# Taking the constant products out of TensorE's waits in a two-block transformer

**Profile.** How to read it: one execution, slowest core, us unless ns; L and a number is a source line. 1 busy time by engine, 2 the same in 40 slices (tenths; PEclk the granted TensorE clock), 3 DMA queues, 4 the chain that set the end, 5 groups by cost and what they waited for, 6 DMA issues and landing times.

```text
span 2668.2 us, 32292 instructions
## 1 busy us (share of the span) xinstructions
PE 2479.8 (93%) x12361; PEld 1999.3 (75%) x12361; DVE 1984.7 (74%) x2252; ACT 1393.8 (52%) x1534; POOL 20.2 (1%) x29
## 2 busy tenths in 40 slices
PE   7997899986978999999999999998899999989998
PEld 3746688864567888888888888886777887868887
DVE  6887886766767898888988898987675553775554
ACT  2404343432236777777777777765444443553543
POOL 0000000000100000000000000000000000000000
PEclk9998899988979999999999999999999999989999
DMA  9462367842336999999999999995123553503452
GB/s 297 155 188 84 122 252 254 283 130 65 126 111 231 353 365 356 364 356 361 358 350 384 364 362 351 369 356 180 65 64 111 177 187 105 190 1 111 158 188 80
DMA packets 274341, 598.11 MB, mean 224 GB/s; under 512 B 28721, under 2 KB 37247, under 8 KB 273025
## 3 DMA queue, kind: packets, MB, share of 16 engines
q1 hardware_dynamic: 252144, 580.30, 61.2%
q10 hardware_dynamic: 22034, 15.67, 2.2%
HBM read 594.87 MB, written 1.06 MB: 223 GB/s over the span
## 4 chain that ended last, share of the span: by engine, by line
PE 82%; DVE 10%; issue 3%; ACT 2%; DMA 2%; ACTq 0%; DVEq 0%; POOLq 0%
PE PS L225 78%; PE PS L247 4%; DMA MOD<-in_s_b_im 1%; DVE H L181 1%; DVE WF L181 1%; DVE AR L181 1%; DVE SMALL L192 1%; DVE MOD L181 1%; ACT WH L217 1%; DVE HF L181 1%; ACT AR L217 1%; DMA RG<-in_moe_w_gate 0%; DVE WF L210 0%; DVE WL L181 0%; DMA ROWS<-in_w_mla_ukv 0%
## 5 line engine op out<-in xcount | busy, mean ns | idle before, releaser
L181 DVE TENSOR_TENSOR WL<-RG,WH 128x1024 fp32r<-128x1024 f32 (+1 forms) x558 | 913.7, 1645 | 415.7 <-ACT WH L217 414.5
L217 ACT ACTIVATE WH<-RG 128x1024 fp32r<-128x1024 f32 (+1 forms) x558 | 779.5, 1401 | 642.9 <-PE PS L225 617.1
L225 PE MATMUL PS<-WH,HTR 128*128 128x512 f32 (+2 forms) x2856 | 832.4, 390 | 31.5 <-DVE HTR L181 12.9
L225 PEld LDWEIGHTS PS<-WH,HTR 128*128 128x128 f32 x2856 | 537.8, 190 | 142.7 <-DVE HTR L181 11.5
L225 PE MATMUL PS<-WL,HTR 128*128 128x512 f32 (+2 forms) x1428 | 496.8, 386 | 0.0
L225 PE MATMUL PS<-WH,ATR 128*128 128x512 f32 x1624 | 455.4, 392 | 7.2 <-DVE ATR L181 7.2
L225 PEld LDWEIGHTS PS<-WH,ATR 128*128 128x128 f32 x1624 | 304.9, 189 | 70.4 <-DVE WL L181 4.9
L225 PE MATMUL PS<-MW,HTR 128*128 128x512 f32 x1332 | 326.7, 394 | 0.2 <-DVE MW L181 0.2
L225 PEld LDWEIGHTS PS<-WL,HTR 128*128 128x128 f32 x1428 | 271.5, 190 | 53.1 <-issue 1.2
L225 PEld LDWEIGHTS PS<-MW,HTR 128*128 128x128 f32 x1332 | 245.9, 188 | 50.0 <-DVE MW L181 0.8
L181 DVE TENSOR_TENSOR MW<-RG,MW 128x2048 fp32r<-128x2048 f32 x112 | 256.0, 2286 | 14.1 <-ACT MW L217 14.0
(11 more groups left out here) (230 smaller groups left out, 1966.5 us busy)
## 6 DMA issues: line engine op xcount, KB each, us to landing
RG<-in_moe_w_gate SPq DMA_DIRECT2D x112, 1024.0 KB, 6.4
RG<-in_moe_w_up SPq DMA_DIRECT2D x112, 1024.0 KB, 6.6
RG<-in_moe_w_down SPq DMA_DIRECT2D x112, 1024.0 KB, 6.9
RG<-in_w_ff SPq DMA_DIRECT2D x64, 1024.0 KB, 5.1
RG<-in_mod_w SPq DMA_DIRECT2D x48, 1024.0 KB, 5.3
RG<-in_w_in SPq DMA_DIRECT2D x34, 1024.0 KB, 7.0
RG<-in_w_out SPq DMA_DIRECT2D x16, 1024.0 KB, 5.0
RG<-in_ffn_w_gate SPq DMA_DIRECT2D x14, 1024.0 KB, 5.3
```

The source lines that it names most:

```text
L181: return self.did(lambda: self.e.tensor_tensor(o, a, b, op))
L217: return self.did(lambda: self.e.activation(o, a, f, bias=bias, scale=scale))
L225: return self.did(lambda: self.e.matmul(o, l, r, start=start, stop=stop))
```

**Starting point.**

- median of 3 runs: 2669.0 us (2667.55 to 2674.15)
- the profiled execution's own time: 2670.04 us
- its span in the profile: 2668.2 us
- mean granted clock of TensorE: 0.964 of full speed
- PE busy: 2479.8 us (93%)
- DVE busy: 1984.7 us (74%)
- ACT busy: 1393.8 us (52%)
- the chain that ended last: PE 82%, DVE 10%, issue 3%, ACT 2%

**Reference program.**

```python
for layer in range(DEPTH):               # DEPTH = 2, second block
    h = rms_norm(x, mix_norm_g)
    q, k, v, ... = split(h @ w_in)       # inputs of three attention kinds
    o = concat(diff_attention(...), stick_breaking(...), latent_attention(...))
    x = x + o @ w_out
    x = x + memory_attention(rms_norm(x, ...), mem, ..., w_q, w_kv, w_o)
    x = x + ff(rms_norm(x, ...))         # w_ff1, then w_ff2, width 4096
```

**Patch.** All calls of `idle` go, and with them the function, the strand `w` with its letters, and `lend` and `keep` at their places of call. Nothing else in any engine's order is changed.

```diff
-    def idle(self, room, kc, n):
-        for _ in range(n):
-            self.mm(room, kc[:, 0:128], kc[:, 128:256], True, True)
...
-    ("second0", "pe"): "kkcxxkxkkkbkdkxxxkkxkkxxxxkxxxxxcxxxxxcxxcxcxkcxcdxddxxxbbdwccwwbcbdcwwwwccwcwdwwwwbdcbccbbbddcbddbbcddcbdccwwwwwwwwwwwwwwwdwwwwcwwccwwwwwwwwwwwwwcwcbccbbcddbbbcbddbdddd",
+    ("second0", "pe"): "kkcxxkxkkkbkdkxxxkkxkkxxxxkxxxxxcxxxxxcxxcxcxkcxcdxddxxxbbdccbcbdccccdbdcbccbbbddcbddbbcddcbdccdcccccbccbbcddbbbcbddbdddd",
...
@@ pe_ffn
-                if n == 0 and up is None:
-                    pe.idle(PS[:, 0, 0:128], KC, 10)
...
-        def pe_warm(pe, stage):
-            for _ in range(ORDERS[stage, "pe"].count("w")):
-                if pe.rooms:
-                    pe.idle(ROOM[pe.rooms[-1]], KC, 1)
-                yield
...
@@ pe_second, second layer alone
-                pe.idle(PS[:, 4, 0:128], KC, 12)
                 yield from pe_norm(pe, 3 * l, ...)
                 yield
-                pe.idle(PS[:, 4, 0:128], KC, 12)
...
@@ pe_memory
-            pe.idle(PS[:, 3, 0:128], KC, 10)
             pe.wait_ge(ma_a, l, "q0")
...
-            pe.idle(PS[:, 3, 0:128], KC, 8)
             pe.wait_ge(ma_v, l, "qT")
...
-                    if (t, b) == (0, 0):
-                        pe.idle(PS[:, 6, 0:128], KC, 6)
...
-            pe.idle(PS[:, 5, 0:128], KC, 5)
             pe.wait_ge(cat_v, l, "l20")
...
@@ pe_program
                 weave(pe, f"second{l}", x=pe_second(pe, l, last()), b=pe_stick(pe, l), c=pe_latent(pe, l), d=pe_diff(pe, l),
-                      k=pe_keys(pe, l), w=pe_warm(pe, f"second{l}"))
-                pe.idle(PS[:, 6, 0:128], KC, 34)
+                      k=pe_keys(pe, l))
                 pe.fence(ends)
                 pe_heads(pe, l, H, 8, (4, 5, 6, 7))
-                pe.idle(PS[:, 0, 0:128], KC, 20)
                 for k0 in range(0, 8, 2):
                     pe.wait_ge(cat_v, l, f"l8{k0}")
                 pe_matmul_out(pe, ("w_out2", l), HT8, 8)
-                pe.idle(PS[:, 7, 0:128], KC, 12)
                 run(pe_norm(pe, 3 * l + 1, ...))
                 pe_memory(pe, l)
-                pe.idle(PS[:, 7, 0:128], KC, 12)
                 run(pe_norm(pe, 3 * l + 2, ...))
```

More of the change, by code:

```diff
@@ L391 @@
 ORDERS = {
-    ("second0", "pe"): "kkcxxkxkkkbkdkxxxkkxkkxxxxkxxxxxcxxxxxcxxcxcxkcxcdxddxxxbbdwccwwbcbdcwwwwccwcwdwwwwbdcbccbbbddcbddbbcddcbdccwwwwwwwwwwwwwwwdwwwwcwwccwwwwwwwwwwwwwcwcbccbbcddbbbcbddbdddd",
+    ("second0", "pe"): "kkcxxkxkkkbkdkxxxkkxkkxxxxkxxxxxcxxxxxcxxcxcxkcxcdxddxxxbbdccbcbdccccdbdcbccbbbddcbddbbcddcbdccdcccccbccbbcddbbbcbddbdddd",
     ("second0", "v"): "bdxkkxcxxxxxxxxxxkxxxxxxxxxxxxxxxxxxxxcxxxxcxxxxkckxccdxxdxkxdcdxddcxxcxdbbcbcdccbdbccdbcbdbdcdccbdccbcdddbdddbcdbdcdb",
     ("second0", "a"): "xkkxkxkbkkxxkxxxxxxxxxxxkxdxxxxxxcxxxxxxxcxxkxxdxxcxddcxccxddxcdbcbdcbcbdbbdcbbdccbdbdbcdbcd",
-    ("second1", "pe"): "xkdkxxkxxxxckxxkkkkkkkkkxxxxxcxxcxxxcxkxcbxdcxcdxdxxxdxbbwccbcbccwdccwcwwwbwddbbbbdbdbcbdddbdccdcccwwwwwwwdwwwwwwwwwwwwwwcwwwbwwwwbbwwbbddccbbcddbdcdcddcccc",
+    ("second1", "pe"): "xkdkxxkxxxxckxxkkkkkkkkkxxxxxcxxcxxxcxkxcbxdcxcdxdxxxdxbbccbcbccdcccbddbbbbdbdbcbdddbdccdcccdcbbbbbddccbbcddbdcdcddcccc",
     ("second1", "v"): "bkxkxxxkxxxxdxcxxxcxxkxcxxxxckxxxdxccdxdkdcxxxdcdxxcdxxbbcbcccdbccbdbdbdbcddbdccbcddbddddbccdbcdcbcd",
@@ L2608, in pe_attend @@
                         pe.wait_ge(s_v, r, "o0")
-                        pe.lend(ob)
                     if i:
@@ L2613, in pe_attend @@
                 yield
-                pe.keep(ob)
                 pv(pe, r, s_pe, s_v, s_a, t, 3, wdt, v_of, ob, A_T)
@@ L2718, in pe_diff @@
                     x.then_inc(da_pe, f"s{t}{z}")
-                    if z == 0:
-                        pe.lend(2)
                 def out(i):
@@ L2741, in pe_diff @@
                 yield
-                pe.keep(2)
                 out(3)
@@ L2977, in pe_stick @@
                 pe.wait_ge(sb_v, l, f"a{t}")
-                pe.lend(4)
                 for i in range(4):
@@ L2989, in pe_stick @@
                 yield
-                pe.keep(4)
                 sb_out(pe, l, t, 3)
@@ L3124, in pe_latent @@
                 pe.wait_ge(la_v, l, k)
-            pe.lend(7)
             qf, kf, wdt_of, v_of = latent_maps()
```

**Effect.** New time over old: 1.0129, so slower.

The kernel without the constant products takes 2703.56 us (median), the one before 2668.28 us in the same comparison: ratio 1.0129, 95% interval 1.0115 to 1.0142, or 34 us (31 to 38) more.

What follows compares the result with a forecast made beforehand. The path was taken to run mostly over short VectorE and ScalarE steps, then TensorE's dense products. From 2669 us, 14 falls x 1.9 = 27 us lost, less 6 us, gave 2690 us, range 2672 to 2710, with 0.80 for slower.

Steps and rivals of the forecast that it cites:

- three terms of the sum: Over both layers of the second block: 14 falls x 1.9 us = 27 us lost, less 6 us, 21 us net.
- what the products are worth, and in what way: TensorE's waits: of about 80 us of constant products nearly all fills waits that stay; what they give is the clock.
- the price of a fall ahead of dense work: At TensorE's waits: one new fall of the clock costs 1.1 to 2.7 us, 1.9 us in the middle.
- The forecast's count of falls: Per layer six: output product, memory norm, two inside memory attention, feed-forward norm, first feed-forward part; two more elsewhere, 14 in all.
- two falls, 3.8 us: Attention and the second layer's projection: two falls more beside six per layer, at 1.9 us each.
- Two falls per layer, 7.6 us in all: Inside memory attention: two of the six falls counted per layer, each priced at 1.9 us.
- The norms: Memory norm and feed-forward norm: one fall of the clock each per layer, at 1.9 us.
- their twelve falls: Output product, memory norm, inside memory attention, feed-forward norm, first feed-forward part: six falls per layer at 1.9 us each.
- 6 us given back: Where a fill outlasts its wait: 6 us of the constant products lie on the path and go with them.
- The rival that fell: Waits of 3 to 4 us: only three or four new falls (7 us), 10 us back, 2666 us; faster 0.07, same 0.13.

**Why the direction was right and three terms of the sum were not.**

**The main cause.** The kernel without the constant products took 34 us more, and 21 us more were forecast. Without them TensorE's granted clock falls to 1.2 GHz in waits that they had filled, and the work behind those waits runs at half rate, much of it on the path. Over the part of the program behind 1900 us, TensorE was busy at the lower clock for 29 us before and 141 us after (busy time in stretches of half a microsecond, each weighted with its share of lower clock). Of those 112 us more, half, about 56, is time lost by TensorE, and 34 us more is what the kernel shows. With the products put back alone between the attention pieces, inside memory attention, or in front of dense work, 8, 12 and 15.5 us came back, and the stages filled again had the lengths of before.

**Right: what the products are worth, and in what way.** The forecast said that they only fill waits and that their worth is the clock. With one group alone taken out, the 34 products per layer whose wait goes on for 4.8 us after them so that the clock falls anyway, the kernel took 1.0008 times its time (0.9999 to 1.0017), where this fifth of all products would have cost 7 us if their number mattered. The Trainium skill, in "TensorE: Matmul & The Clock Gate", Part 1, says that the throttled state is the default and that activity releases it. The trace agrees at the output product, with 0.50 behind a wait of 12.4 us and 1.00 again 5.7 us after the product had begun; in attention 10 us of work did not release it.

**Right: the price of a fall ahead of dense work.** The forecast took 1.1 to 2.7 us for one fall. In the first layer the output product and the wait for the norm behind it grew by 2.7 us, the memory norm and query product by 1.0, and the feed-forward norm with the first part by 2.2 for two falls. The forecast's count of falls held in that layer too: the clock is low at all six places where it put one.

**Wrong: attention.** The forecast booked two falls, 3.8 us, for the attention pieces of both layers and the second layer's projection together. The traces show 6.1 and 6.3 us in attention and 1.7 us in the projection, 14.1 us. What failed was pricing a fall by the dense case, where work soon brings the clock back. In the first layer's attention the clock stayed at 1.2 GHz from 1942.8 to 1963.3 us. Short pieces that had been on the path already took longer, about 1.6 us more before 1934 us and 3.1 us more behind 1954.87 us; and pieces that VectorE's steps had hidden came onto the path between, where eight products make up 9.28 us of the chain and cost about 1.4 us. With the attention products put back alone, attention's length returned to that of before (68.07 us against 68.34; 74.46 without), and the kernel to 1.0098 times the time of before, from 1.0129.

**Too low as well: memory attention.** Two falls per layer, 7.6 us in all, were booked for its inside. It and its output product grew by 7.2 us in the first layer and 6.3 in the second. The two falls were there, at 2028.2 and 2038.4 us; but behind the second the clock was low for 17.1 us, to 2055.5 us, through groups of short products and transposes and into the output product. The step that failed is the same: one price for every fall. With its constant products alone put back, 12 us came back. The norms cost less than was booked, so that all places outside attention and the projection sum to 24.0 us, by luck close to the 22.8 booked for their twelve falls.

**Wrong: 6 us given back.** The forecast took off 6 us for fills that outlast their wait. No stage of the first layer became shorter by more than 0.01 us. From the transposes of the attention output on, all fills of that layer end 0.3 to 4.8 us before the wait behind them does, so they had nothing to give back. The largest leads found, where TensorE with the fill gone starts the work behind it earlier against the trace before, are 0.7 us at 1942 us, 0.8 at 2349 us and 0.5 at the second layer's output product, 2 us together where 6 were booked; a lead of 2.7 us at 2239 us is gone at the next wait. The measured parts, 24.0 + 14.1 = 38 us, hold these leads already and make up the distance of the two profiled executions (2706.6 less 2668.2 us), as the parts of one difference must; executions scatter by some us, and over all of them the distance is 34 us. The low price of attention and these 6 us both made the forecast too low.

**The rival that fell.** The forecast's way to a time not slower was that waits of 3 to 4 us broken by short work leave the clock up, and that overrunning fills give back 10 us. The clock did not stay up: each of the four waits of 3.6 us ahead of a norm in the two layers ended with a fall, between 0.2 us before its end and 1.3 us after it. In the first of them the clock fell at 2017.9 us, although the sixteen transposes behind the wait had begun at 2016.61.

**What to carry to other kernels.**

Where TensorE waits between short pieces of work, look at the granted clock of the pieces behind the wait, and price the low clock by how long it lasts there, not by one rise of dense work. A piece that is hidden at the full clock can become the path at half of it. A stage in which TensorE waits for VectorE may be a shelter or not: the transposes of the attention output ran at half the clock and their stage kept its length, and attention lost 6.1 us. Look at where a filler ends: the 20 products that end 1.1 us ahead of the first layer's output product kept that stage at 25.63 us, where it took 27.5 to 28.3 us without them, and the 34 ahead of the transposes, which end 4.8 us too early, brought nothing that the runs resolve.

**What the runs showed of the hardware that was not expected.**

TensorE's records show it busy without a break from 1942.92 to 1953.0 us in the kernel after, and the granted clock stayed at 0.50 all that time, and to 1963.3 us; in the output product it was back after 5.7 us. The same products, behind constant products that had kept the engine going, ran at 1.00 with 0.70 us for a pair of records instead of 1.22. Timeline after, then of the run with the attention products back:

```profile
1942.92 1.22 PE L225 MATMUL PS<-AR 64*128 64x256 f32 x2 [2.54 <-ACT AR L218]
1944.07 1.22 PE L225 MATMUL PS<-MOD,KC 128*128 128x256 f32 x2
```

```profile
1937.98 3.51 PE L225 MATMUL PS<-KC 128*128 128x128 f32 x30
1941.42 0.70 PE L225 MATMUL PS<-AR 64*128 64x256 f32 x2
1942.05 0.70 PE L225 MATMUL PS<-MOD,KC 128*128 128x256 f32 x2
```

The engine thus worked for 10 us at the low clock without its rising, while a clock that was up stayed up under the same work. Where the difference comes from was not tried.
